# Expert weights laid over the partitions by groups of neighbouring rows

## What was changed

A chunk of w_gate or w_up has 256 neighbouring rows of 512 words. Before, partition p took rows p and 128 + p; now it takes rows 2p and 2p + 1, one run of 4 KB. A chunk of w_down was 256 rows by 512 columns; now it is 128 rows (p takes row 4p + k) by 1024 columns, again a run of 4 KB. To match, the transposes take every second word of the token rows and every fourth word of the activations, the products of w_down go over four k and two banks in each half, and ScalarE copies banks 4 and 6 out two chunks later than before.

```diff
                     if c < 16:
                         w = w_gate if c < 8 else w_up
                         src = w[bass.ds(expert, 1), c % 8 * CK * P:(c % 8 + 1) * CK * P, :]
+                        src = src.rearrange("e (p k) n -> p (e k n)", p=P)
                     else:
-                        cb, half = (c - 16) // 2, c % 2
-                        src = w_down[bass.ds(expert, 1), half * CK * P:(half + 1) * CK * P, cb * 512:(cb + 1) * 512]
-                    sp.dma_start(e_ring[s], src.rearrange("e (k p) n -> p (e k) n", p=P)).then_inc(e_loaded[s], 16)
+                        half, k = (c - 16) // 4, c % 4
+                        src = w_down[bass.ds(expert, 1), :, half * CHUNK:(half + 1) * CHUNK]
+                        src = src.rearrange("e (p k) n -> p k (e n)", p=P)[:, k, :]
+                    sp.dma_start(e_ring[s].rearrange("p k n -> p (k n)"), src).then_inc(e_loaded[s], 16)
...
                 for kk in range(8):
                     k = 8 * g + kk
-                    last = transpose_r(banks[2 + g], kk, xg_all[:, k * P:(k + 1) * P])
+                    rows = k // CK * CK * P + k % CK
+                    last = transpose_r(banks[2 + g], kk, xg_all[:, rows:rows + (P - 1) * CK + 1:CK])
...
                 for f in range(4):
-                    last = transpose_r(banks[0], f, act_all[:, f * P:(f + 1) * P])
+                    last = transpose_r(banks[0], f, act_all[:, f:D_EXP:4])
...
-                        last = products(4 + (c - 16) // 2, actT, CK * (c % 2) + kk, c % E_SPLIT_SLOTS, kk, 4)
+                        last = products(4 + (c - 16) // 4 * 2 + kk, actT, c % 4, c % E_SPLIT_SLOTS, kk, 4)
...
-                    if cb % 2 == 0:
+                    if cb % 2:
                         act.wait_ge(e_done, used + (16 + 2 * cb + 2))
-                        nc.scalar.activation(yb[:, cb * 512:(cb + 1) * 512], banks[4 + cb][0:R, :], ACT.Copy) \
+                        nc.scalar.activation(yb[:, (cb - 1) * 512:cb * 512], banks[3 + cb][0:R, :], ACT.Copy) \
                             .then_inc(y_act, 1)
```

## What the kernel has to compute

```python
a = lax.ragged_dot(xs, w_gate, sizes)      # w_gate, w_up: (32, 2048, 512)
u = lax.ragged_dot(xs, w_up, sizes)
y = lax.ragged_dot(jax.nn.silu(a) * u, w_down, sizes)   # w_down: (32, 512, 2048)
y = y * gate.reshape(-1)[order][:, None].astype(y.dtype)
return jax.ops.segment_sum(y, tok, num_segments=n).reshape(b, s, d)
```

## Baseline

| | before |
|---|---|
| median of 3 timed runs | 2883.11 us |
| span of the profiled execution | 2875.5 us |
| mean granted TensorE clock | 0.957 |
| TensorE matmuls busy | 2642.4 us (92%) |
| VectorE busy | 1790.4 us (62%) |
| ScalarE busy | 1441.3 us (50%) |
| share of the chain that ended last: TensorE, line 831 | 38% |
| packets of the queue that loads the weights | 272976, 529.75 MB |
| median from issue to landing: w_gate, w_up, w_down | 8.2, 5.3, 7.8 us |

### Its profile

The page is one execution under the profiler, slowest core; times in us unless marked ns, Lnnn a source line. Parts: engine busy times, 40 slices in busy tenths (PEclk is TensorE's granted clock), DMA queues, the critical chain, the costliest instruction groups (busy, mean ns, idle before and its releaser), DMA issues.

```text
span 2875.5 us, 35167 instructions
## 1 busy us (share of the span) xinstructions
PE 2642.4 (92%) x11768; PEld 1840.3 (64%) x11768; DVE 1790.4 (62%) x2289; ACT 1441.3 (50%) x1726; POOL 373.5 (13%) x498
## 2 busy tenths in 40 slices
PE   7998889998999989999999599999999999999993
PEld 5646667787778777788785355555555555555551
DVE  3365673135642466634323688888888888888886
ACT  3103333223322333312222388788788788888872
POOL 0030000003320134000000111111111111111120
PEclk9999999999999999999999699999999999999996
DMA  4122212222223222444323599999999999999994
GB/s 163 62 76 92 74 58 68 96 95 81 74 81 96 95 73 79 164 173 165 100 95 133 176 343 353 338 348 355 342 352 352 344 356 343 350 348 346 360 359 190
DMA packets 288436, 585.54 MB, mean 204 GB/s; under 512 B 27504, under 2 KB 29728, under 8 KB 280928
## 3 DMA queue, kind: packets, MB, share of 16 engines
q1 hardware_dynamic: 272976, 529.75, 53.4%
q10 hardware_dynamic: 9312, 34.98, 3.2%
q0 software_dynamic: 6064, 19.67, 2.1%
HBM read 565.94 MB, written 35.68 MB: 209 GB/s over the span
## 4 chain that ended last, share of the span: by engine, by line
PE 83%; DVE 8%; ACT 3%; issue 3%; DMA 2%; POOL 1%; ACTq 0%; DVEq 0%; POOLq 0%; SPq 0%
PE bank L831 38%; PE bank L553 27%; PE bank L574 9%; PE bank L677 2%; PE bank L818 1%; ACT parts L882 1%; DVE parts L1208 1%; DVE mem L1595 1%; PE bank L724 1%; PE bank L663 1%; DMA mem<-x 1%; PE bank L782 1%; PE bank L728 1%; DVE mem L1387 0%; DMA mem<-expert_rows 0%
## 5 line engine op out<-in xcount | busy, mean ns | idle before, releaser
L831 PE MATMUL bank<-parts 128*64 128x512 f32 x4608 | 1096.7, 400 | 3.9 <-DVE parts L1598 3.8
L1584 DVE TENSOR_TENSOR parts<-mem,parts 128x1024 fp32r<-128x1024 f32 x768 | 903.3, 1220 | 152.4 <-ACT parts L1137 146.1
L831 PEld LDWEIGHTS bank<-parts 128*64 128x64 f32 x4608 | 630.0, 137 | 458.9 <-issue 35.6
L553 PE MATMUL bank<-parts 128*128 128x512 f32 x3648 | 866.4, 398 | 20.1 <-ACT mem L1013 6.3
L1137 ACT ACTIVATE parts<-mem 128x1024 fp32r<-128x1024 f32 x768 | 789.1, 1055 | 132.1 <-PE bank L831 123.8
L553 PEld LDWEIGHTS bank<-parts 128*128 128x128 f32 x3648 | 693.2, 191 | 173.4 <-issue 10.4
L1208 DVE TENSOR_TENSOR parts<-mem,parts 128x1024 fp32r<-128x1024 f32 (+1 forms) x208 | 260.4, 1253 | 678.7 <-ACT parts L882 676.9
L882 ACT ACTIVATE parts<-mem 128x1024 fp32r<-128x1024 f32 (+1 forms) x208 | 218.2, 1051 | 826.4 <-PE bank L553 517.2
L574 PE MATMUL bank<-parts 128*128 128x512 f32 x1152 | 263.3, 391 | 3.1 <-DVE parts L1208 3.1
L574 PEld LDWEIGHTS bank<-parts 128*128 128x128 f32 x1152 | 217.2, 189 | 48.7 <-DVE parts L1208 3.5
L487 POOL COPY mem<-mem 64x1 uint32 x32 | 29.4, 919 | 1016.4 <-DVE mem L1606 1016.4
(11 more groups left out here) (232 smaller groups left out, 1707.2 us busy)
## 6 DMA issues: line engine op xcount, KB each, us to landing
mem<-w_gate SPq DMA_DIRECT2D x256, 512.0 KB, 8.2
mem<-w_up SPq DMA_DIRECT2D x256, 512.0 KB, 5.3
mem<-w_down SPq DMA_DIRECT2D x256, 512.0 KB, 7.8
mem<-w_in SPq DMA_DIRECT2D x136, 512.0 KB, 3.3
mem<-w_o SPq DMA_DIRECT2D x32, 512.0 KB, 3.6
gates<-mem ACTq DMA_DIRECT2D x10, 1024.0 KB, 3.9
mem<-gates ACTq DMA_DIRECT2D x10, 1024.0 KB, 6.9
mem<-x ACTq DMA_DIRECT2D x8, 1024.0 KB, 10.4
```

What stands on the lines that cost most here:

```text
L553: last = nc.tensor.matmul(banks[bank + f][:, :], lhsT=ww[:, kk, f * P:(f + 1) * P], rhs=xx[:, k, :], start=k == 0 and i == 0, stop=k == CK ...
L831: last = nc.tensor.matmul(banks[bank][0:R, :], lhsT=xx[:, k, :], rhs=ww[:, kk, :], start=k == 0 and i == 0, stop=k == ks - 1 and i == len( ...
L1584: V.tensor_tensor(e_low[cc % E_SPLIT_SLOTS], e_ring[cc % E_SLOTS], e_high[cc % E_SPLIT_SLOTS].bitcast(F32), ALU.subtract).then_inc(e_low_r ...
```

## A guess before measuring

TensorE was taken to bound the expert stage. Faster loads, w_down's new order, the later copies and the strided transposes at an unchanged 147 ns a load summed to 0 us: 2884 us, range 2866 to 2904.

## Timing with the edit

Run time went up by 0.78%.

The kernel after took 2904.90 us (median of 4 runs, 2901.15 to 2906.55), the kernel before beside it 2882.82 us: a ratio of 1.0078 with a 95% interval of 1.0063 to 1.0092. It became 22 us slower (18 to 27 us by the interval). In the two profiled executions the spans are 2875.5 and 2902.2 us, 26.7 us apart.

The account below looks back on a forecast made before the run.

Parts of the forecast that it names:

- the 20 strided transposes of a tile cost nothing: Expert stage, TensorE: 16 transposes at stride 2 and 4 at stride 4 keep 147 ns a weight load, 0 us.
- faster loads release nothing: Expert stage, weight DMAs: 4 KB runs may relieve the DMA engines, but ring and split buffers hide load latency, 0 us.
- the new order of w_down's products and the later copies cost nothing: Expert stage: still 144 products a tile, same shapes; last two banks copied together at tile end, four split chunks waiting, 0 us.
- the wait behind the first eight of a tile's 20 transposes would take them in: TensorE, each tile: the first eight transposes have 0.94 us of waiting behind them, the last twelve 0.17 us.
- The rival: Four transpose loads at stride 4 take twice as long and show in full: 19 us, 2902 us; chance three in ten.
- a chance of getting faster: Expert stage: relief of SBUF or of the clock, 0.97 on average, priced by no row; chance of faster 0.20.

## Afterwards

### Why the prediction was wrong

Forecast was no change: 2884 us, in a range of 2866 to 2904 us. The kernel took 2904.90 us. The step that failed is that the 20 strided transposes of a tile cost nothing, "at an unchanged 147 ns a load" the sum being 0 us: the time of a transpose's weight load was taken over from neighbouring words to strided ones.

The main cause is the strided read in the 20 transposes of a tile. With only those reads changed, and the old loads kept, the kernel took 2909.07 us; with everything changed but those reads, 2881.43 us, against 2882.23 us for the kernel before in the same runs. A transpose's load of its stationary operand (a weight load) took 211 ns in place of 147. About half of the loss is that time itself, and half is more time at TensorE's lower clock, which came with it.

- That faster loads release nothing was right. Loads landed 0.4 to 1.1 us sooner and the DMA share of the stage fell from 1.00 to 0.95, but no engine of the stage had waited for a load. The changed kernel with plain reads in its transposes has these loads, and its ratio to the kernel before is 0.9999.
- That the new order of w_down's products and the later copies cost nothing was right: the changed kernel with plain reads has these too.
- That the wait behind the first eight of a tile's 20 transposes would take them in was right: it went from 0.94 to 0.54 us while they went from 0.85 to 1.25 us. Behind the last twelve there was 0.17 us, and they went from 1.49 to 2.18 us. From the start of these twelve to the first product it became 0.45 us more, and a tile at full clock took 0.44 us longer, 13.6 us in 31 tiles.
- The rival, given three chances in ten, named this mechanism but put it on the four loads at stride 4 alone, 19 us. With those alone the kernel took 2888.93 us, 6.7 us more, at about 198 ns a load. Stride 2 was as dear, 211 ns. That the rival's 2902 us lies near the measured time is luck: it had neither the loads at stride 2 nor the clock's part.
- The Trainium skill, "SBUF — State Buffer", section "Door 1: The DMA port swizzle", says that an SBUF line has 16 bytes and needs two hits for full bandwidth, and that "how far you can stride for free depends on dtype: 4 fp32, 8 bf16, 16 int8". The measurement here differs: at stride 2, which leaves two 4-byte words to each such line, a weight load went from 147 to 211 ns, and at stride 4 to about 198 ns.
- The clock was mentioned only as a chance of getting faster. It took the other half of the loss: TensorE was at its lower level for 102.8 us of 31 tiles in place of 64.8, and what these tiles spend beyond 31 times the shortest rose from 26.5 to 40.5 us. That this too comes with the strided reads is shown, since they alone, with the old loads, repeat both numbers.

What of the strided reads made the clock stay low longer is open. Its drops begin at the end of a tile's transposes, before the change too (0.53 from 2176 to 2179 us). The Trainium skill, "TensorE: Matmul & The Clock Gate", section "Part 4: PE-mode transpose", says of the transpose mode that it does not count as busy for the gate in the same way. The place of the drops agrees; but six more plain transposes in a tile brought less beyond 31 of the shortest, 19.8 us, not more.

The runs point to the length of a tile, and with it to how the tiles fall against the clock's changes. Three kernels with shortest tiles of 36.83 to 36.86 us, one with the token rows read at stride 2, one with the activations at stride 4 and one with four more plain transposes, show the same alternation of that tile and one of about 38.2 us, with 23.2 to 26.5 us beyond 31 of the shortest and 58.0 to 64.9 us at the lower clock. With both strides and a shortest tile of 37.06 us, every fourth tile holds a drop about twice as long. No kernel with plain reads reached 37.06 us, so it is not shown that the length alone would do it.

### What to carry to other kernels

A layout that gives DMA longer runs moves its permutation somewhere else; look at the engine that then reads with a stride, and price that on the engine that bounds the stage. Before changing loads, look for waits on loads: here a DMA share of 1.00 with none of them was no bottleneck, as the new loads without the strided reads measured 0.9999. Where TensorE's clock drops once or so in each iteration, a single time can hide a cost: here the token rows' stride of 2 alone measured 1.0004 while its iterations at full clock were 0.21 us longer, so read the iteration's shortest pitch beside the total.

### What the runs showed of the hardware

- Reading the stationary operand with a stride of two 4-byte words costs as much as with a stride of four: 211 and about 198 ns a load of 64 x 128 words, 147 ns for neighbouring words.
- The clock's cost did not grow steadily with the length of the iteration: with shortest tiles of 36.62, 36.86, 36.98 and 37.06 us (the last with strided reads) 31 tiles took 26.5, 23.2, 19.8 and 40.5 us beyond 31 of the shortest, in one trace of each; TensorE was at its lower level for 64.8, 58.0, 51.2 and 102.8 us of these 31 tiles. The two strides alone lengthen the shortest tile by 0.21 and 0.22 us and the median by 1.4 and 6.7 us; together they lengthen the median by 26.8 us.
